# Decay rows of a gated-delta stage: cumulative-sum products against rows spread by DMA, with the mask added on GpSimd

## The chip, the core and the metric

The kernel runs on one core of one Trainium2 chip. The metric is the device time of one execution in microseconds (us), the median of several runs. The engines are PE (TensorE, matmuls), DVE (VectorE), ACT (ScalarE), POOL (GpSimd) and SP (SyncE, which here only starts DMAs).

## The reference

The model is a two-layer encoder step over 1024 prompt tokens and 32 sample tokens, width 1024. Layer 0 mixes tokens with a gated delta rule (8 heads of 128), layer 1 with latent attention; each is followed by a convolutional feed-forward part. The change touches only the chunk step of layer 0:

```python
def gdn_chunk_step(S, inp):
    q, k, v, g, beta = inp
    G = jnp.cumsum(g, axis=-1)
    gam = jnp.exp(jnp.where(incl, G[..., :, None] - G[..., None, :], -jnp.inf))
    kk = jnp.einsum('bhik,bhjk->bhij', k, k)
    a_mat = jnp.where(strict, beta[..., :, None] * kk * gam, 0.0)
    eG = jnp.exp(G)[..., None]
    rhs = jnp.concatenate([beta[..., None] * v, beta[..., None] * k * eG], axis=-1)
    sol = lax.linalg.triangular_solve(jnp.eye(C) + a_mat, rhs, left_side=True, lower=True, unit_diagonal=True)
    u, w = sol[..., :GDN_DV], sol[..., GDN_DV:]
    v_new = u - jnp.einsum('bhck,bhkv->bhcv', w, S)
    qk = jnp.einsum('bhik,bhjk->bhij', q, k) * gam
    o = jnp.einsum('bhck,bhkv->bhcv', q * eG, S) + jnp.einsum('bhij,bhjv->bhiv', qk, v_new)
    k_dec = k * jnp.exp(g_last[..., None] - G)[..., None]
    S_new = jnp.exp(g_last)[..., None, None] * S + jnp.einsum('bhck,bhcv->bhkv', k_dec, v_new)
    return S_new, o
```

G, the running sum of the log decay, is needed in two layouts: with tokens on the partitions (a column per head), and as a row, the same on all partitions, with tokens along the free axis. The row gives exp(G) for the queries and, with the column subtracted and a causal mask added, the decay matrix gam.

## The kernel before

The program has one instruction stream per engine, written out by hand; each engine works in order, and semaphores (`wait_ge`, `then_inc`) join them. First come the input projections with their convolution, whose results go to the DRAM tensor `scr`. Then the recurrent stage works through nine token tiles: tiles 0 to 7 of 128 prompt tokens each and tile 8 of the 32 sample tokens. All else (gate, output projection, feed-forward, attention) follows and is untouched.

In the stage, tile i's triangular matrix is inverted in six levels (four for tile 8), by doubling blocks. `pe_gdn` sets the order on PE: level n of tile i is `pe_pp(i, n)` (L873) and `pe_tn(i, n)` (L887, the last level L889), eight matmuls each, one per head, in two groups of four. ScalarE copies the first product out of PSUM (`act_pp`, L1062), and VectorE subtracts the second and transposes the result (`vec_level`, L1217 and L1221). In between PE does the work of the neighbours: for tile a = i + 1 the transposes of keys and queries to token order (`pe_t1k`, `pe_t1q`, L896), the Gram products (`pe_kk`, `pe_kq`, L941); for tile b = i - 1 the state products (L966, L975, L991, L992, L1000).

The decay row of tile a is made on PE as well. GpSimd copies the log decay g of each head along 128 columns (`pool_gb`, L1290, into SQ[1]); `pe_gb` multiplies it with the triangular constant C_CUM (L924), so that every partition of PSUM holds G as a row; ScalarE takes exp of that (`act_eg`, L1084). `pe_mask` then repeats the product and adds the mask C_NEG (0, or -1e30 above the diagonal) by a product with the identity (L933, L934). `act_gam` (L1098) takes exp of it with the column of -G (GCN) as bias. All of it lies in banks 6 and 7 of PSUM, which `pe_kq` and `pe_ks` also use.

GpSimd also makes the block masks of the levels: `pool_mask(i, n)` (L1313) multiplies the tile's matrix M1 with constant n into AM, and `pe_pp(i, n)` waits for mask n + 1. The squares and sums behind the normalisation of keys are `act_sqk` (L1068) and `vec_red` (L1186); `act_eg` waits for that sum, since it overwrites the squares. GpSimd's order for a tile is:

```python
if a <= LAST:
    pool_gb(p, a)
pool_mask(p, i, 2)
pool_mask(p, i, 3)
if a <= LAST:
    pool_rho(p, a)
for n in range(4, TL[i] + 1):
    pool_mask(p, i, n)
if a <= LAST:
    pool_mask(p, a, 0)
    pool_mask(p, a, 1)
    pool_qe(p, a)
```

SyncE starts no DMA within the stage; its next load of weights waits for the stage's end. ScalarE's queue loads keys, queries and values of later tiles.

Of the kernel before, what the change touches and what calls it, by code (L numbers as in the profile page):

```python
# [16 lines left out]
HEADS = 8  # L17
GT = SEQ // 128
# [90 lines left out]
def build(nc, xT, cT, cB, ws, wada0, wada, par, cst, s0, cs, rows, msk, pckv, pkpe, y, o_gdn, o_gcv, s_gdn, o_fcv, o_ckv, o_kpe):  # L109
# [4 lines left out]
    with ctx:  # L114
# [46 lines left out]
        def phase_memory(start, names):  # L161
            out, o = [], start
            for name, shape, dt in names:
# [27 lines left out]
            + [(n, W8, fp32) for n in ("KF0", "KF1", "KF2", "QE0", "QE1", "QE2", "VF", "SQ0", "SQ1", "VB0", "VB1", "VB2", "GAM",  # L191
                                       "M10", "M11", "AM0", "AM1", "AM2", "UU0", "UU1", "UU2", "TT0", "TT1", "SP0", "PP")])
        KF, QE, VF, SQ, VB, GAM, M1, AM, UU, TT, SP0, PP = (units[0:3], units[3:6], units[6], units[7:9], units[9:12], units[12],
                                                            units[13:15], units[15:18], units[18:21], units[21:23], units[23], units[24])
        KD = phase_memory(RAW_AT, [("KD0", W8, fp32), ("KD1", W8, fp32), ("KD2", W8, fp32)])
        AQ = phase_memory(RAW_AT + 3 * 4096, [("AQ0", W8, fp32), ("AQ1", W8, fp32), ("AQ2", W8, fp32)])
        SS0 = KF[0]


# [34 lines left out]
        for q in (0, 2):  # L234
# [30 lines left out]

        scr = nc.dram_tensor("scr", (QKVB + ZB, 128, T), fp32, kind="Internal").ap()


# [24 lines left out]
            "sqc_rdy", "ss_ps", "rs_rdy", "rb_ps", "og_rdy", "oh_rdy", "ol_rdy", "rb_ev"))  # L293
        ln_g, sum_rdy, mean_ps, cen_rdy, lsq_rdy, var_ps, std_rdy, nrl_rdy, x_rdy = (sem(n) for n in (
            "ln_g", "sum_rdy", "mean_ps", "cen_rdy", "lsq_rdy", "var_ps", "std_rdy", "nrl_rdy", "x_rdy"))
        psf_rdy, uf_ev, cf_ch, cf_rdy, sil_rdy, ft_rdy, fh_rdy, fl_rdy, dn_ps, dn_ev, tlf_rdy = (sem(n) for n in (
# [11 lines left out]
            "v_ld", "t1k_ps", "t1q_ps", "t1v_ps", "sqk_rdy", "sqq_rdy", "ssk_rdy", "ssq_rdy", "rho_rdy", "kd_rdy", "vb_rdy"))  # L308
        gb_rdy, gb_ps, eg_rdy, mask_ps, gam_rdy, kk_ps, m1_rdy, kq_ps, aq_rdy, qe_rdy = (sem(n) for n in (
            "gb_rdy", "gb_ps", "eg_rdy", "mask_ps", "gam_rdy", "kk_ps", "m1_rdy", "kq_ps", "aq_rdy", "qe_rdy"))  # L310
        am_rdy, u_rdy, t_rdy, pp_ps, pp_rdy, tn_ps = (sem(n) for n in ("am_rdy", "u_rdy", "t_rdy", "pp_ps", "pp_rdy", "tn_ps"))
# [508 lines left out]
        LAST = GT  # L820
# [55 lines left out]
        def pe_tn(e, i, n):  # L876
            P = TP[i]
            U = UU[i % 3]
            for g in G2:
                e.wait_ge(u_rdy, uv(i, n, g))  # L880
                e.wait_ge(pp_rdy, lv(i, n, g))
                if n == 0:
                    past(e, uf_rdy, 2 * (i - 1) + g + 1)
                for h in heads(g):
                    out = PS[0:P, 2 + g, (h % 4) * 128:(h % 4) * 128 + P]
                    if n < TL[i] - 1:
                        mm = e.matmul(out, U[0:P, h, 0:P], PP[0:P, h, 0:P], start=True, stop=True)  # L887
                    else:
                        mm = e.matmul(out, PP[0:P, h, 0:P], U[0:P, h, 0:P], start=True, stop=True)  # L889
                mm.then_inc(tn_ps, 1)  # L890
# [26 lines left out]

        def pe_gb(e, i):
            P = TP[i]
            e.wait_ge(gb_rdy, i + 1)  # L920
            past(e, aq_rdy, 2 * i)
            for g in G2:
                for h in heads(g):
                    mm = e.matmul(PS[:, FB_ + g, (h % 4) * 128:(h % 4) * 128 + P], SQ[1][0:P, h, :], con(C_CUM, P, P), start=True, stop=True)  # L924
                mm.then_inc(gb_ps, 1)

        def pe_mask(e, i):
            P = TP[i]
            for g in G2:
                e.wait_ge(eg_rdy, 2 * i + g + 1)  # L930
                for h in heads(g):
                    out = PS[0:P, FB_ + g, (h % 4) * 128:(h % 4) * 128 + P]
                    e.matmul(out, SQ[1][0:P, h, 0:P], con(C_CUM, P, P), start=True, stop=False)  # L933
                    mm = e.matmul(out, con(C_ID, P, P), con(C_NEG, P, P), start=False, stop=True)  # L934
                mm.then_inc(mask_ps, 1)

# [11 lines left out]
        def pe_kq(e, i):  # L948
            if i < 2:
                e.wait_ge(gam_rdy, 8 * (i + 1))  # L950
            else:
                e.wait_ge(s_rdy, 2 * (i - 1))
            pe_gram(e, i, FB_, QE[i % 3], kq_ps)

        def pe_ks(e, i):
            P, S = TP[i], state(i)
            if i < LAST - 1:
                e.wait_ge(gam_rdy, 8 * (i + 3))
            else:
                e.wait_ge(aq_rdy, 2 * (LAST + 1))  # L960
            if i == LAST:
                e.wait_ge(s0_ld, 16)
            past(e, s_rdy, 2 * i)
            for g in G2:
                for h in heads(g):
                    mm = e.matmul(PS[0:P, FB_ + g, (h % 4) * 128:(h % 4) * 128 + 128], KF[i % 3][:, h, 0:P], S[:, h, :], start=True, stop=True)  # L966
                mm.then_inc(ks_ps, 1)

        def pe_ur(e, i):
            P = TP[i]  # L970
            for g in G2:
                e.wait_ge(uf_rdy, 2 * i + g + 1)
                e.wait_ge(r_rdy, 2 * i + 2)
                for h in heads(g):
                    mm = e.matmul(PS[0:P, FB_ + g, (h % 4) * 128:(h % 4) * 128 + 128], UU[i % 3][0:P, h, 0:P], VB[i % 3][0:P, h, :], start=True, stop=True)  # L975
                mm.then_inc(ur_ps, 1)
# [25 lines left out]

        def pe_gdn(e):
            pe_t1k(e, 0)
            pe_gb(e, 0)
            pe_t1q(e, 0)
            pe_mask(e, 0)
            pe_kk(e, 0)
            pe_kq(e, 0)
            pe_t1v(e, 0)  # L1010
            for i in range(GT + 1):
                a, b = i + 1, i - 1
                for n in range(TL[i]):
# [9 lines left out]
                    pe_tn(e, i, n)  # L1023
                    if n == 0 and a <= LAST:
                        pe_gb(e, a)
                    if n == 1 and a <= LAST:
                        pe_mask(e, a)
                    if n == 2 and b >= 0:
# [41 lines left out]
        def act_kd(a, i):  # L1070
            P = TP[i]
            past(a, sn_ps, 2 * (i - 2))
            for h in range(HEADS):
                ins = a.activation(KD[i % 3][0:P, h, :], PS[0:P, FA + h // 4, (h % 4) * 128:(h % 4) * 128 + 128], ACT.Identity,
                                   scale=EKD[0:P, 8 * i + h:8 * i + h + 1])
                if h % 4 == 3:
                    ins.then_inc(kd_rdy, 1)

        def act_eg(a, i):
            P = TP[i]  # L1080
            a.wait_ge(ssk_rdy, i + 1)
            for g in G2:
                a.wait_ge(gb_ps, 2 * i + g + 1)
                a.activation(grp(SQ[0], g)[:, :, 0:P], bank(FB_ + g, 128, P), ACT.Exp).then_inc(eg_rdy, 1)  # L1084

        def act_sqq(a, i):
            P = TP[i]
            a.wait_ge(t1q_ps, 2 * i + 2)
            a.wait_ge(mask_ps, 2 * i + 2)
            a.activation(SQ[1][0:P, :, :], two(FA, P), ACT.Square).then_inc(sqq_rdy, 1)  # L1090

        def act_gam(a, i, g):
            P = TP[i]
            a.wait_ge(mask_ps, 2 * i + g + 1)
            past(a, m1_rdy, 2 * i)
            past(a, aq_rdy, 2 * i)
            for h in heads(g):
                a.activation(GAM[0:P, h, 0:P], PS[0:P, FB_ + g, (h % 4) * 128:(h % 4) * 128 + P], ACT.Exp,  # L1098
                             bias=GCN[0:P, 8 * i + h:8 * i + h + 1]).then_inc(gam_rdy, 1)
# [26 lines left out]
        def act_gdn(a):  # L1126
            load_kq(a, 0)
            load_v(a, 0)
            load_kq(a, 1)
            act_sqk(a, 0)  # L1130
            act_kd(a, 0)
# [68 lines left out]
        def vec_init(v, i):  # L1200
            P = TP[i]
            v.wait_ge(am_rdy, am(i, 0) + 1)
            for g in G2:
                v.tensor_tensor(grp(UU[i % 3], g, P)[:, :, 0:P], con(C_ID, P, P).unsqueeze(1).to_broadcast([P, 4, P]),
                                grp(AM[am(i, 0) % 3], g, P)[:, :, 0:P], ALU.subtract).then_inc(u_rdy, 1)
            for g in G2:
                v.wait_ge(u_rdy, uv(i, 0, g))
                v.transpose(grp(TT[i % 2], g, P)[:, :, 0:P], grp(UU[i % 3], g, P)[:, :, 0:P]).then_inc(t_rdy, 1)

        def vec_level(v, i, n):  # L1210
            P = TP[i]
            U, W = UU[i % 3], TT[i % 2]
            for g in G2:
# [72 lines left out]

        def pool_gb(p, i):
            P = TP[i]
            past(p, ssq_rdy, i)
            p.tensor_copy(SQ[1][0:P, :, :], BETAG[0:P, i, 0:8].unsqueeze(2).to_broadcast([P, 8, 128])).then_inc(gb_rdy, 1)  # L1290

# [31 lines left out]
        def pool_gdn(p):  # L1323
            pool_gb(p, 0)
            pool_rho(p, 0)
# [3 lines left out]
            for i in range(GT + 1):  # L1329
                a = i + 1  # L1330
                if a <= LAST:
                    pool_gb(p, a)
                pool_mask(p, i, 2)
# [1042 lines left out]
        def _(sp):  # L2376
# [17 lines left out]
            with sp.Fori(1, S_WO // 2) as i:  # L2394
                for u in range(2):
                    load(2 * i + u, u)
            load(S_WO - 1, 0)
            sp.wait_ge(oo_rdy, GT + 1)
            sp.wait_ge(s_rdy, 2 * GT + 2)
# [314 lines left out]
```

## Time and profile before

| | us |
|---|---|
| median of 3 runs (lowest, highest) | 3416.5 (3413.77, 3416.7) |
| the profiled execution | 3419.38 |
| its span, first to last instruction | 3417.2 |
| PE busy in the span | 3177.6 (93%) |
| VectorE, ScalarE, GpSimd busy | 1889.6 (55%), 1062.3 (31%), 942.6 (28%) |

The profiled execution is a run of its own with the profiler on; the 2.2 us between its time and its span lie outside the first and last instruction. Busy shares are means over the whole span, in which the recurrent stage, from about 490 to 905 us, is one part with a pattern of its own; it is read from the order of its instructions.

### The profile page before, as it was taken

How to read it: one execution, taken by the hardware profiler on the slowest of the kernel's cores; microseconds unless marked ns; L12 is line 12 of the kernel's file. 1: busy time of each engine (PE TensorE's matmuls, PEld its weight loads, DVE VectorE, ACT ScalarE, POOL GpSimd, SP SyncE). 2: the span in 40 equal slices, each digit the busy share in tenths (PEclk: the TensorE clock that was granted, in tenths of full speed). 3: DMA queues.
4: the chain of work that ended last, by engine and by line, in shares of the span. 5: the costliest groups of instructions: out<-in, count | busy, mean ns of one | idle time of the engine just before them, and what ended most of it. 6: DMA issues, size and time to landing. Idle time of an engine off the chain costs nothing. (4 is left out here: it accounts for less than half of the span.)

```text
span 3417.2 us, 51854 instructions
## 1 busy us (share of the span) xinstructions
PE 3177.6 (93%) x19337; PEld 2949.3 (86%) x19337; DVE 1889.6 (55%) x2852; ACT 1062.3 (31%) x1961; POOL 942.6 (28%) x673
## 2 busy tenths in 40 slices
PE   5999988999799999999999988989799999999996
PEld 2999978999568999999998776767689999999994
DVE  3999966566233645555456754434336545545555
ACT  1222223444213522222222643333326222222224
POOL 0322215555032422222222212010124322222222
PEclk8999999999779999999999999999999999999998
DMA  4444641110211111111111020000211111111111
GB/s 202 168 167 162 214 146 38 33 38 19 99 57 37 34 47 43 43 46 46 43 43 43 26 72 25 32 26 26 77 37 35 46 48 44 43 43 49 43 37 52
DMA packets 83909, 216.12 MB, mean 63 GB/s; under 512 B 9224, under 2 KB 40712, under 8 KB 82640
## 3 DMA queue, kind: packets, MB, share of 16 engines
q1 hardware_dynamic: 32928, 122.84, 10.4%
q10 hardware_dynamic: 50864, 91.67, 8.1%
q8 instruction: 79, 1.29, 0.2%
q14 instruction: 38, 0.31, 0.0%
HBM read 185.78 MB, written 28.71 MB: 63 GB/s over the span
## 5 line engine op out<-in xcount | busy, mean ns | idle before, releaser
L338 PE MATMUL PS<-HH,WH 128*128 128x354 f32 (+1 forms) x3528 | 1161.4, 329 | 80.3 <-issue 23.2
L342 PE MATMUL PS<-HH,WL 128*128 128x354 f32 (+1 forms) x3528 | 1152.9, 327 | 0.0
L341 PE MATMUL PS<-HL,WH 128*128 128x354 f32 (+1 forms) x3528 | 1152.2, 327 | 0.0
L334 POOL TENSOR_TENSOR WL<-RAW,WH 128x1024 fp32r<-128x1024 f32 x193 | 508.4, 2634 | 1116.1 <-ACT WH L329 1116.1
L338 PEld LDWEIGHTS PS<-HH,WH 128*128 128x128 f32 x3528 | 672.1, 190 | 96.9 <-issue 81.4
L341 PEld LDWEIGHTS PS<-HL,WH 128*128 128x128 f32 x3528 | 672.4, 191 | 2.2
L342 PEld LDWEIGHTS PS<-HH,WL 128*128 128x128 f32 x3528 | 670.6, 190 | 0.0
L1702 DVE SCALAR_TENSOR_TENSOR X<-PS,ADA,X 128x354 f32<-128x354 f32 (+1 forms) x704 | 329.6, 490 | 437.5 <-PE PS L342 436.8
L329 ACT ACTIVATE WH<-RAW 128x1024 fp32r<-128x1024 f32 x199 | 211.0, 1060 | 553.4 <-PE PS L338 553.1
L338 PE MATMUL PS<-FH,WH 128*128 128x354 f32 (+1 forms) x960 | 326.0, 340 | 9.9 <-DVE X L1702 9.8
L1677 DVE SCALAR_TENSOR_TENSOR CF<-UF,PSF,CF 128x1060 f32<-128x1060 f32 x176 | 333.7, 1952 | 0.0
L341 PE MATMUL PS<-FL,WH 128*128 128x354 f32 (+1 forms) x960 | 311.4, 324 | 0.0
L342 PE MATMUL PS<-FH,WL 128*128 128x354 f32 (+1 forms) x960 | 310.8, 324 | 0.0
L338 PEld LDWEIGHTS PS<-FH,WH 128*128 128x128 f32 x960 | 180.6, 188 | 29.7 <-DVE X L1702 13.7
L756 DVE CUSTOM_DVE_ANT_0 PS<-ADR,CB 128x1024 f32<-128x1024 f32 x144 | 182.9, 1270 | 5.7 <-DMA ADR<-wada 1.3
L342 PEld LDWEIGHTS PS<-FH,WL 128*128 128x128 f32 x960 | 181.9, 190 | 0.0
L341 PEld LDWEIGHTS PS<-FL,WH 128*128 128x128 f32 x960 | 181.2, 189 | 0.0
L1674 DVE TENSOR_SCALAR CF<-UF,PSF 128x1060 f32<-128x1060 f32 x88 | 65.2, 782 | 204.4 <-ACT UF L1538 183.4
L1535 ACT ACTIVATE UF<-PS,PSF 128x354 f32<-128x354 f32 x176 | 91.8, 552 | 200.1 <-PE PS L342 194.8
L1313 POOL TENSOR_TENSOR AM<-M,CST 128x1024 f32<-128x1024 f32 (+1 forms) x61 | 135.1, 2227 | 67.6 <-PE PS L873 60.7
L1542 ACT ACTIVATE CF<-CF,PSF 128x1060 f32<-128x1060 f32 x42 | 49.7, 1183 | 313.2 <-DVE CF L1677 313.2
L1627 POOL COPY TLF<-UF 128x4 f32 (+1 forms) x88 | 37.2, 452 | 305.6 <-ACT UF L1538 305.6
(289 smaller groups left out, 4063.5 us busy)
## 6 DMA issues: line engine op xcount, KB each, us to landing
RAW<-ws SPq DMA_DIRECT2D x199, 512.0 KB, 3.2
ADR<-wada ACTq DMA_DIRECT2D x72, 512.0 KB, 4.9
scr<-V ACTq DMA_DIRECT2D x32, 530.0 KB, 3.5
AD<-wada SPq DMA_DIRECT2D x4, 2048.0 KB, 23.7
X<-xT SPq DMA_DIRECT2D x1, 4240.0 KB, 17.0
ZL<-scr ACTq DMA_DIRECT2D x8, 530.0 KB, 3.3
scr<-OH ACTq DMA_DIRECT2D x8, 530.0 KB, 2.7
KF<-scr ACTq DMA_DIRECT2D x8, 512.0 KB, 3.9
```

The lines of the kernel that those rows point to most:

```text
L329: e.activation(WH[u][:, :], RAW[:, u, :], ACT.Copy).then_inc(hi_done, 1)
L334: e.tensor_tensor(WL[u][:, :], RAW[:, u, :], WH[u][:, :].bitcast(fp32), ALU.subtract).then_inc(lo_done, 1)
L338: mm = e.matmul(out, WH[w][:, c:c + 128], mh, start=first, stop=False)
L341: e.matmul(out, WH[w][:, c:c + 128], ml, start=False, stop=False)
L342: return e.matmul(out, WL[w][:, c:c + 128], mh, start=False, stop=last)
L756: ins = v.tensor_tensor_reduce(out=PS[:, B_ADA:B_ADA + 2, :].rearrange("p b c -> p (b c)"), in0=ADR[:, 3 * u + q, :], in1=CB[:, st, :], sc ...
L1313: p.tensor_tensor(AM[x % 3][0:P, :, 0:P], M1[i % 2][0:P, :, 0:P], con(C_MASK + n, P, P).unsqueeze(1).to_broadcast([P, 8, P]), ALU.mult).th ...
L1535: a.activation(UF[:, half, GAP + c0:GAP + c0 + cw], src[:, 0:cw], ACT.Identity, bias=bias).then_inc(up_ev, 1)
L1542: a.activation(CF[:, 0, :], CF[:, 0, :], ACT.Silu, bias=PSF[:, f, 4:5]).then_inc(sil_rdy, 1)
L1674: ins = v.tensor_scalar(CF[:, half, :], src, w, None, ALU.mult)
L1677: ins = v.scalar_tensor_tensor(CF[:, half, :], src, w, CF[:, half, :], ALU.mult, ALU.add)
L1702: ins = v.scalar_tensor_tensor(X[:, m, a:a + w], PS[:, 6 + k % 2, a - c0:a - c0 + w], ADA[:, s, 2 * KB + m, st:st + 1], X[:, m, a:a + w], ...
```

## The change

The row of G is no longer made on PE for tiles 1 to 8. At the stage's start PE transposes GCN, the column form of -G of all nine tiles (72 columns), in one instruction; ScalarE copies it with the sign turned; SyncE writes the 72 rows to a DRAM tensor, `gsc`, and reads back, for each of tiles 1 to 8, its eight rows of 128 into a new tile GB, the same 4 KB on every partition. `act_eg` takes exp of GB in one instruction; then `pool_gm` adds the mask to GB in place on GpSimd; `act_gam` reads GB. GB takes the place of UU's third buffer in SBUF. Tile 0 keeps the old way. Some waits follow: `pe_kq` and `pe_ks` wait for `aq_rdy` (the bank is read by VectorE) instead of `gam_rdy`.

```diff
         def pe_gdn(e):
+            pe_gt(e)
             pe_t1k(e, 0)
-            pe_gb(e, 0)
+            pe_gb(e)
             pe_t1q(e, 0)
-            pe_mask(e, 0)
+            pe_mask(e)
...
                     pe_tn(e, i, n)
-                    if n == 0 and a <= LAST:
-                        pe_gb(e, a)
-                    if n == 1 and a <= LAST:
-                        pe_mask(e, a)
                     if n == 2 and b >= 0:
                         pe_ks(e, b)
...
+        def pe_gt(e):
+            e.transpose(PS[0:8 * (GT + 1), 3, 0:128], GCN[:, :], ident).then_inc(ab_ps, 1)
...
+        def act_gt(a):
+            a.wait_ge(ab_ps, 3)
+            a.activation(GTR[0:8 * (GT + 1), :], PS[0:8 * (GT + 1), 3, 0:128], ACT.Copy, scale=-1.0).then_inc(gx, 1)
+
         def act_eg(a, i):
             P = TP[i]
             a.wait_ge(ssk_rdy, i + 1)
+            if i:
+                a.wait_ge(gb_ld, 16 * i)
+                a.activation(SQ[0][:, :, 0:P], GB[:, :, 0:P], ACT.Exp).then_inc(eg_rdy, 2)
+                return
...
         def act_sqq(a, i):
             P = TP[i]
             a.wait_ge(t1q_ps, 2 * i + 2)
-            a.wait_ge(mask_ps, 2 * i + 2)
+            if i:
+                a.wait_ge(ssq_rdy, i)
+            else:
+                a.wait_ge(gb_ps, 4)
...
         def act_gam(a, i, g):
             P = TP[i]
-            a.wait_ge(mask_ps, 2 * i + g + 1)
+            if i:
+                a.wait_ge(gb_rdy, i + 1)
+            else:
+                a.wait_ge(gb_ps, 2 + g + 1)
...
+                src = GB[0:P, h, 0:P] if i else PS[:, FB_ + g, (h % 4) * 128:(h % 4) * 128 + 128]
...
         def vec_init(v, i):
             P = TP[i]
             v.wait_ge(am_rdy, am(i, 0) + 1)
+            past(v, ur_ps, 2 * (i - 1))
...
-        def pool_gb(p, i):
+        def pool_gb(p):
+            p.tensor_copy(SQ[1][:, :, :], BETAG[:, 0, 0:8].unsqueeze(2).to_broadcast([128, 8, 128])).then_inc(gb_rdy, 1)
+
+        def pool_gm(p, i):
             P = TP[i]
-            past(p, ssq_rdy, i)
-            p.tensor_copy(SQ[1][0:P, :, :], BETAG[0:P, i, 0:8].unsqueeze(2).to_broadcast([P, 8, 128])).then_inc(gb_rdy, 1)
+            p.wait_ge(eg_rdy, 2 * i + 2)
+            p.tensor_tensor(GB[0:P, :, 0:P], GB[0:P, :, 0:P], con(C_NEG, P, P).unsqueeze(1).to_broadcast([P, 8, P]), ALU.add).then_inc(gb_rdy, 1)
...
                 a = i + 1
                 if a <= LAST:
-                    pool_gb(p, a)
+                    pool_gm(p, a)
                 pool_mask(p, i, 2)
                 pool_mask(p, i, 3)
...
             load(S_WO - 1, 0)
+            sp.wait_ge(gx, 9)
+            sp.dma_start(gsc, GTR[0:8 * (GT + 1), :]).then_inc(gt_st, 16)
+            sp.wait_ge(gt_st, 16)
+            for i in range(1, GT + 1):
+                if i > 1:
+                    sp.wait_ge(gam_rdy, 8 * i)
+                sp.dma_start(GB[:, :, :], gsc[8 * i:8 * i + 8, :].rearrange("h t -> (h t)").partition_broadcast(128)).then_inc(gb_ld, 16)
             sp.wait_ge(oo_rdy, GT + 1)
```

The order of instructions on GpSimd, from the scaling of tile 1's queries (QE) on; the two AM rows are masks 2 and 3 of tile 1. Before:

```order
L1321 TENSOR_TENSOR QE_99<-QE_99,SQ_102 128x1024 [waits kq_ps,t1q_ps,eg_rdy]
L1290 COPY SQ_103<-BETAG 128x1024 [waits ssq_rdy]
L1313 TENSOR_TENSOR AM_110<-M_109,CST 128x1024 [waits pp_ps,m1_rdy]
L1313 TENSOR_TENSOR AM_111<-M_109,CST 128x1024 [waits u_rdy,m1_rdy]
L1296 TENSOR_SCALAR SSE<-SSA 128x8 [waits ssk_rdy]
```

and with the change:

```order
L1342 TENSOR_TENSOR QE_99<-QE_99,SQ_102 128x1024 [waits kq_ps,t1q_ps,eg_rdy]
L1311 TENSOR_TENSOR GB<-GB,CST 128x1024 [waits eg_rdy]
L1334 TENSOR_TENSOR AM_110<-M_109,CST 128x1024 [waits pp_ps,m1_rdy]
L1334 TENSOR_TENSOR AM_111<-M_109,CST 128x1024 [waits u_rdy,m1_rdy]
L1317 TENSOR_SCALAR SSE<-SSA 128x8 [waits ssk_rdy]
```

The copy into SQ is replaced, in its place, by the mask addition on GB, which waits for the exponential of tile 2's decay rows (`eg_rdy`).

The order on PE over levels 0 and 1 of tile 1 (KF_97 and QE_100 are tile 2's keys and queries). Before, with the first two of 16 mask rows:

```order
L873 MATMUL PS<-TT_117,AM_112 128x128 x8
L896 MATMUL PS<-CST,KF_97 128x128 x8
L887 MATMUL PS<-PP,UU_114 128x128 x8
L924 MATMUL PS<-CST,SQ_103 128x128 x8
L873 MATMUL PS<-TT_117,AM_110 128x128 x8
L896 MATMUL PS<-CST,QE_100 128x128 x8
L887 MATMUL PS<-PP,UU_114 128x128 x8
L933 MATMUL PS<-CST,SQ_103 128x128
L934 MATMUL PS<-CST 128x128
```

and with the change:

```order
L876 MATMUL PS<-TT_117,AM_112 128x128 x8
L901 MATMUL PS<-CST,KF_97 128x128 x8
L892 MATMUL PS<-PP,UU_114 128x128 x8
L876 MATMUL PS<-TT_117,AM_110 128x128 x8
L901 MATMUL PS<-CST,QE_100 128x128 x8
L892 MATMUL PS<-PP,UU_114 128x128 x8
L876 MATMUL PS<-TT_117,AM_111 128x128 x8
L946 MATMUL PS<-KF_97 128x128 x8
```

The groups of L924 and of L933 with L934 are gone, and level 1's first product stands right behind level 0's second.

## Rows read from the trace of the kernel before

**Rows 1.** Busy time by engine, 600 to 640 us; columns as headed.

```profile
core 0: us, PE busy (x) PEld busy (x) DVE busy (x) ACT busy (x) POOL busy (x), PEclk, DMA share, GB/s
600.00:640.00 40.00, 39.70 (x354) 39.40 (x353) 24.06 (x51) 16.01 (x42) 23.40 (x13) 1.00 0.13 35
```

**Rows 2.** PE in order of time, tile 2: start us, us, engine line, operands, half-matmuls.

```profile
602.59 1.95 PE L873 MATMUL PS<-TT,AM 128*128 128x128 f32 x16
...
607.04 1.95 PE L924 MATMUL PS<-CST,SQ 128*128 128x128 f32 x16
...
608.82 1.95 PE L873 MATMUL PS<-TT,AM 128*128 128x128 f32 x16
...
613.81 0.39 PE L933 MATMUL PS<-CST,SQ 128*128 128x128 f32 x2
...
617.38 1.95 PE L873 MATMUL PS<-TT,AM 128*128 128x128 f32 x16
...
619.17 1.95 PE L941 MATMUL PS<-KF 128*128 128x128 f32 x16
```

**Rows 3.** GpSimd in order of time, tile 2.

```profile
602.93 2.36 POOL L1321 TENSOR_TENSOR QE<-QE,SQ 128x1024 f32<-128x1024 f32 x1 [13.05 <-PE PS L941]
605.22 1.04 POOL L1290 COPY SQ<-BETAG 128x1024 f32<-128x1024 f32 x1
606.22 4.69 POOL L1313 TENSOR_TENSOR AM<-M,CST 128x1024 f32<-128x1024 f32 x2
...
614.72 7.14 POOL L1313 TENSOR_TENSOR AM<-M,CST 128x1024 f32<-128x1024 f32 x3
...
647.52 2.35 POOL L1321 TENSOR_TENSOR QE<-QE,SQ 128x1024 f32<-128x1024 f32 x1 [13.04 <-PE PS L941]
```

**Rows 4.** ScalarE and VectorE in order of time, tile 2.

```profile
605.45 1.02 ACT L1068 ACTIVATE SQ<-PS 128x1024 f32<-128x1024 f32 x1 [0.27 <-PE PS L896]
...
609.02 1.18 DVE L1186 TENSOR_REDUCE SSA<-SQ 128x8 f32<-128x1024 f32 x1
610.23 1.09 ACT L1084 ACTIVATE SQ<-PS 128x512 f32<-128x512 f32 x2 [1.69 <-DVE SSA L1186]
```

**Rows 5.** Instructions of line 924: count, duration min/median/max in ns.

```profile
L924 PE MATMUL PS<-CST,SQ x144: 271/275/421, 497.3 to 831.8; 128*128 128x128 f32 x128, 32*128 32x32 f32 x16
```

**Rows 6.** PE in order of time, tile 7, with tile 8's decay products.

```profile
825.57 1.95 PE L873 MATMUL PS<-TT,AM 128*128 128x128 f32 x16
...
830.11 1.97 PE L924 MATMUL PS<-CST,SQ 32*128 32x32 f32 x16
832.00 2.05 PE L873 MATMUL PS<-TT,AM 128*128 128x128 f32 x16
...
836.64 0.24 PE L933 MATMUL PS<-CST,SQ 32*32 32x32 f32 x2
...
837.77 2.05 PE L873 MATMUL PS<-TT,AM 128*128 128x128 f32 x16
839.75 0.69 PE L941 MATMUL PS<-KF 128*32 128x32 f32 x16
```

**Rows 7.** Instructions of line 1313, GpSimd's level masks: min/median/max in ns.

```profile
L1313 POOL TENSOR_TENSOR AM<-M,CST x61: 712/2362/2378, 510.2 to 868.0; 128x1024 f32<-128x1024 f32 x56, 32x256 f32<-32x256 f32 x5
```

**Rows 8.** PE in order of time, tile 0, levels 3 and 4.

```profile
545.20 2.07 PE L887 MATMUL PS<-PP,UU 128*128 128x128 f32 x16
...
549.35 2.07 PE L887 MATMUL PS<-PP,UU 128*128 128x128 f32 x16
```

**Rows 9.** Busy time by engine around the start of tile 0; columns as in rows 1.

```profile
511.70:518.90 7.20, 0.01 (x1) 0.00 (x0) 6.28 (x4) 1.85 (x8) 7.20 (x4) 0.71 0.29 74
518.90:524.20 5.30, 5.26 (x25) 5.29 (x25) 0.49 (x1) 1.20 (x2) 4.80 (x3) 0.50 0.01 3
```

**Rows 10.** PE in order of time, start of tile 0.

```profile
518.94 3.75 PE L873 MATMUL PS<-TT,AM 128*128 128x128 f32 x16 [7.23 <-DVE TT L1208]
...
524.20 2.30 PE L887 MATMUL PS<-PP,UU 128*128 128x128 f32 x16
526.33 1.95 PE L924 MATMUL PS<-CST,SQ 128*128 128x128 f32 x16
```

**Rows 11.** DMA issues: KB each, median us from issue to landing.

```profile
KF<-scr ACTq DMA_DIRECT2D x8, 512.0 KB, 3.9
```

More of the change, by code:

```diff
@@ L191, in build @@
             + [(n, W8, fp32) for n in ("KF0", "KF1", "KF2", "QE0", "QE1", "QE2", "VF", "SQ0", "SQ1", "VB0", "VB1", "VB2", "GAM",
-                                       "M10", "M11", "AM0", "AM1", "AM2", "UU0", "UU1", "UU2", "TT0", "TT1", "SP0", "PP")])
-        KF, QE, VF, SQ, VB, GAM, M1, AM, UU, TT, SP0, PP = (units[0:3], units[3:6], units[6], units[7:9], units[9:12], units[12],
-                                                            units[13:15], units[15:18], units[18:21], units[21:23], units[23], units[24])
+                                       "M10", "M11", "AM0", "AM1", "AM2", "UU0", "UU1", "GB", "TT0", "TT1", "SP0", "PP")])
+        KF, QE, VF, SQ, VB, GAM, M1, AM, UU, GB, TT, SP0, PP = (units[0:3], units[3:6], units[6], units[7:9], units[9:12], units[12],
+                                                            units[13:15], units[15:18], units[18:20], units[20], units[21:23], units[23],
+                                                            units[24])
         KD = phase_memory(RAW_AT, [("KD0", W8, fp32), ("KD1", W8, fp32), ("KD2", W8, fp32)])
@@ L197, in build @@
         SS0 = KF[0]
+        GTR = TT[1][:, 0, :]
         ZL, SQC, OG, RS8, ROWS = phase_memory(FREE, [
@@ L266, in build @@
         scr = nc.dram_tensor("scr", (QKVB + ZB, 128, T), fp32, kind="Internal").ap()
+        gsc = nc.dram_tensor("gsc", ((GT + 1) * HEADS, 128), fp32, kind="Internal").ap()
         x_ld, par_ld, c_ld = sem("x_ld"), sem("par_ld"), sem("c_ld")
@@ L293, in build @@
             "sqc_rdy", "ss_ps", "rs_rdy", "rb_ps", "og_rdy", "oh_rdy", "ol_rdy", "rb_ev"))
-        ln_g, sum_rdy, mean_ps, cen_rdy, lsq_rdy, var_ps, std_rdy, nrl_rdy, x_rdy = (sem(n) for n in (
-            "ln_g", "sum_rdy", "mean_ps", "cen_rdy", "lsq_rdy", "var_ps", "std_rdy", "nrl_rdy", "x_rdy"))
+        sum_rdy, mean_ps, cen_rdy, lsq_rdy, var_ps, std_rdy, nrl_rdy, x_rdy = (sem(n) for n in (
+            "sum_rdy", "mean_ps", "cen_rdy", "lsq_rdy", "var_ps", "std_rdy", "nrl_rdy", "x_rdy"))
         psf_rdy, uf_ev, cf_ch, cf_rdy, sil_rdy, ft_rdy, fh_rdy, fl_rdy, dn_ps, dn_ev, tlf_rdy = (sem(n) for n in (
@@ L308, in build @@
             "v_ld", "t1k_ps", "t1q_ps", "t1v_ps", "sqk_rdy", "sqq_rdy", "ssk_rdy", "ssq_rdy", "rho_rdy", "kd_rdy", "vb_rdy"))
-        gb_rdy, gb_ps, eg_rdy, mask_ps, gam_rdy, kk_ps, m1_rdy, kq_ps, aq_rdy, qe_rdy = (sem(n) for n in (
-            "gb_rdy", "gb_ps", "eg_rdy", "mask_ps", "gam_rdy", "kk_ps", "m1_rdy", "kq_ps", "aq_rdy", "qe_rdy"))
+        gb_rdy, gb_ps, eg_rdy, gb_ld, gt_st, gam_rdy, kk_ps, m1_rdy, kq_ps, aq_rdy, qe_rdy = (sem(n) for n in (
+            "gb_rdy", "gb_ps", "eg_rdy", "gb_ld", "gt_st", "gam_rdy", "kk_ps", "m1_rdy", "kq_ps", "aq_rdy", "qe_rdy"))
         am_rdy, u_rdy, t_rdy, pp_ps, pp_rdy, tn_ps = (sem(n) for n in ("am_rdy", "u_rdy", "t_rdy", "pp_ps", "pp_rdy", "tn_ps"))
@@ L877, in pe_tn @@
             P = TP[i]
-            U = UU[i % 3]
+            U = UU[i % 2]
             for g in G2:
@@ L883, in pe_tn @@
                     past(e, uf_rdy, 2 * (i - 1) + g + 1)
+                    if i == 0:
+                        e.wait_ge(gx, 9)
                 for h in heads(g):
@@ L916, in pe_t1v, with pe_gb, pe_mask @@
             pe_to_tokens(e, i, VF, FA, t1v_ps)
[L918 to L921, printed above, removed]
+        def pe_gb(e):
+            e.wait_ge(gb_rdy, 1)
             for g in G2:
                 for h in heads(g):
-                    mm = e.matmul(PS[:, FB_ + g, (h % 4) * 128:(h % 4) * 128 + P], SQ[1][0:P, h, :], con(C_CUM, P, P), start=True, stop=True)
+                    mm = e.matmul(PS[:, FB_ + g, (h % 4) * 128:(h % 4) * 128 + 128], SQ[1][:, h, :], con(C_CUM), start=True, stop=True)
                 mm.then_inc(gb_ps, 1)
-        def pe_mask(e, i):
-            P = TP[i]
+        def pe_mask(e):
             for g in G2:
-                e.wait_ge(eg_rdy, 2 * i + g + 1)
+                e.wait_ge(eg_rdy, g + 1)
                 for h in heads(g):
[L932 to L935, printed above, removed]
+                    out = PS[:, FB_ + g, (h % 4) * 128:(h % 4) * 128 + 128]
+                    e.matmul(out, SQ[1][:, h, :], con(C_CUM), start=True, stop=False)
+                    mm = e.matmul(out, ident, con(C_NEG), start=False, stop=True)
+                mm.then_inc(gb_ps, 1)
+        def pe_gt(e):
+            e.transpose(PS[0:8 * (GT + 1), 3, 0:128], GCN[:, :], ident).then_inc(ab_ps, 1)
         def pe_gram(e, i, b, rhs, done):
@@ L948, in pe_kq @@
         def pe_kq(e, i):
-            if i < 2:
-                e.wait_ge(gam_rdy, 8 * (i + 1))
+            if i == 0:
+                e.wait_ge(gam_rdy, 8)
+            elif i == 1:
+                e.wait_ge(aq_rdy, 2)
             else:
@@ L956, in pe_ks @@
             P, S = TP[i], state(i)
[L957 to L960, printed above, removed]
+            e.wait_ge(aq_rdy, 2 * min(i + 2, LAST + 1))
             if i == LAST:
@@ L974, in pe_ur @@
                 for h in heads(g):
-                    mm = e.matmul(PS[0:P, FB_ + g, (h % 4) * 128:(h % 4) * 128 + 128], UU[i % 3][0:P, h, 0:P], VB[i % 3][0:P, h, :], start=True, stop=True)
+                    mm = e.matmul(PS[0:P, FB_ + g, (h % 4) * 128:(h % 4) * 128 + 128], UU[i % 2][0:P, h, 0:P], VB[i % 3][0:P, h, :], start=True, stop=True)
                 mm.then_inc(ur_ps, 1)
@@ L1081, in act_eg @@
             a.wait_ge(ssk_rdy, i + 1)
+            if i:
+                a.wait_ge(gb_ld, 16 * i)
+                a.activation(SQ[0][:, :, 0:P], GB[:, :, 0:P], ACT.Exp).then_inc(eg_rdy, 2)
+                return
             for g in G2:
-                a.wait_ge(gb_ps, 2 * i + g + 1)
-                a.activation(grp(SQ[0], g)[:, :, 0:P], bank(FB_ + g, 128, P), ACT.Exp).then_inc(eg_rdy, 1)
+                a.wait_ge(gb_ps, g + 1)
+                a.activation(grp(SQ[0], g), bank(FB_ + g), ACT.Exp).then_inc(eg_rdy, 1)
         def act_sqq(a, i):
@@ L1097, in act_gam @@
             for h in heads(g):
-                a.activation(GAM[0:P, h, 0:P], PS[0:P, FB_ + g, (h % 4) * 128:(h % 4) * 128 + P], ACT.Exp,
+                src = GB[0:P, h, 0:P] if i else PS[:, FB_ + g, (h % 4) * 128:(h % 4) * 128 + 128]
+                a.activation(GAM[0:P, h, 0:P], src, ACT.Exp,
                              bias=GCN[0:P, 8 * i + h:8 * i + h + 1]).then_inc(gam_rdy, 1)
@@ L1129, in act_gdn @@
             load_kq(a, 1)
+            act_gt(a)
             act_sqk(a, 0)
@@ L1202, in vec_init @@
             v.wait_ge(am_rdy, am(i, 0) + 1)
+            past(v, ur_ps, 2 * (i - 1))
             for g in G2:
-                v.tensor_tensor(grp(UU[i % 3], g, P)[:, :, 0:P], con(C_ID, P, P).unsqueeze(1).to_broadcast([P, 4, P]),
+                v.tensor_tensor(grp(UU[i % 2], g, P)[:, :, 0:P], con(C_ID, P, P).unsqueeze(1).to_broadcast([P, 4, P]),
                                 grp(AM[am(i, 0) % 3], g, P)[:, :, 0:P], ALU.subtract).then_inc(u_rdy, 1)
@@ L1207, in vec_init @@
                 v.wait_ge(u_rdy, uv(i, 0, g))
-                v.transpose(grp(TT[i % 2], g, P)[:, :, 0:P], grp(UU[i % 3], g, P)[:, :, 0:P]).then_inc(t_rdy, 1)
+                v.transpose(grp(TT[i % 2], g, P)[:, :, 0:P], grp(UU[i % 2], g, P)[:, :, 0:P]).then_inc(t_rdy, 1)
         def vec_level(v, i, n):
             P = TP[i]
-            U, W = UU[i % 3], TT[i % 2]
+            U, W = UU[i % 2], TT[i % 2]
             for g in G2:
@@ L1323, in pool_gdn @@
         def pool_gdn(p):
-            pool_gb(p, 0)
+            pool_gb(p)
             pool_rho(p, 0)
```

## The prediction

> **What bounds the kernel now.** I read the views from the stage inwards. The change touches the recurrent stage alone, about 490 to 905 us of the span, so the first view is the busy time of a stretch in its middle [rows 1]: the matrix engine PE is busy 39.70 of 40 us at full granted clock, while VectorE has 24.06, ScalarE 16.01 and GpSimd 23.40. PE is the bound there, and a matmul taken away is worth its time only if PE's next instruction is free to start.
>
> The second view, PE in order of time through one token tile, gives the rhythm [rows 2]. Names of mine: pp(n) is the first product of level n (L873), tn(n) the second (L887), kk the product of keys with keys (L941). Eight matmuls of 128x128 take 1.79 us (kk is 1.79 after pp(2): 619.17 - 617.38). Between tn(0) and pp(1) stands the cumulative-sum product for the next tile (607.04 to 608.82, 1.78 us), and between tn(1) and pp(2) its repetition with the mask (613.81 to 617.38, 3.57 us). There is almost no gap.
>
> The third view is GpSimd in the same tile [rows 3]. A tile lasts 44.59 us (602.93 to 647.52). GpSimd scales the queries (2.36 us), copies the decay into a wide tile (1.04) and makes two level masks, together 4.69 us from 606.22. The first of them ends near 608.57, and pp(1), which reads it, starts at 608.82. So this mask is finished only just in time, and no idle time betrays it: such nearly critical work is what to look for here.
>
> The fourth view is ScalarE and VectorE just after [rows 4]: the squares of the next tile's keys at 605.45, their sum from 609.02 for 1.18 us, hence to 610.20, and only then, at 610.23, the exponential of the decay rows ("EG"), 1.09 us in two halves.
>
> **The change part by part.**
>
> *Removed from PE.* 144 half-matmul records on L924 are 72 matmuls in nine tiles [rows 5]; the change keeps the first tile's. Seven full tiles lose 1.78 + 3.57 = 5.35 us each, 37.5 us together. Tile 8 has 32 tokens, and its two pieces cost about 1.9 and 1.1 us [rows 6]: 832.00 - 830.11, and 837.77 - 836.64. Gross relief: 40.5 us.
>
> *Removed from and added to GpSimd.* The 1.04 us copy goes and the mask addition (pool_gm) comes, **in the same place: ahead of the two level masks of the running tile**, as the GpSimd excerpt shows. It is a two-input operation on 128x1024 like the masks: 2.36 us median [rows 7]. Bounds from that row: 0.71 (the small form) to 2.38; I take 2.36, the same shape and engine. The duration is the smaller matter. pool_gm adds in place, so it waits for EG, which reads the unmasked rows. EG waits for the sum that ends at 610.20. The old copy waited for nothing late and ran at 605.22. GpSimd runs in order, so the mask for pp(1), whose own inputs were ready long before, now queues behind that wait.
>
> Worked out with the tile of [rows 2, 3, 4]: sum done 610.20; EG, now one instruction of 128x1024, 610.23 to 611.25 (1.02, as the square of that size takes); pool_gm and one mask 4.69 (the pair of [rows 3]); about 0.3 for hand-overs (my estimate; VectorE to ScalarE took 0.03 here). pp(1) starts near 616.25 instead of 608.82, **7.43 us late**. Nothing before that can shift EG: squares, level 0 and the sum are as they were. PE, without the cumulative product, stands idle from 607.04 to 616.25, 9.2 us.
>
> *After the wait.* The second mask ends near 618.4 and the chain of small operations that forms rho (3.8 us before: from the end of the mask pair, 610.91, to the next masks at 614.72 [rows 3]) near 622.2. pp(2) needs the one and kk's reader on VectorE the other; by the next lines pp(2) starts near 624 and kk near 626, so both have some 4 us to spare and cost nothing. With no mask product between tn(1) and pp(2), PE also waits for VectorE's subtraction and transpose: first-tile levels that have nothing in between took 549.35 - 545.20 = 4.15 us where two groups of eight need 3.58 [rows 8], so 0.57 us per tile.
>
> *The clock.* In the stretch before tile 0, PE was idle 7.2 us; the mean granted clock of that stretch was 0.71 and that of the next, busy one 0.50, 1.2 GHz [rows 9]. The same three groups that follow our wait (pp, eight transposes, tn) then took 526.33 - 518.94 = 7.39 us [rows 10], against 607.04 - 602.59 = 4.45 at full clock [rows 2]. The idle time here is longer, so I take 7.39; 4.45 is the other bound.
>
> *Sum of a tile.* Before, pp(1) to kk: 619.17 - 608.82 = 10.35 us. After: 7.39 + 0.57 + 1.79 = 9.75. With the 7.43 in front: 7.43 + 9.75 - 10.35 = **+6.83 us**, seven times: 47.8. For the one with tile 8 next, EG (about 0.5) and pool_gm (0.71 [rows 7]) are small: pp(1) comes 7.61 + 0.5 + 0.71 + 2.35 + 0.3 = 11.5 us after pp(0) instead of 832.00 - 825.57 = 6.43, 5.1 late; before, pp(1) to kk took 839.75 - 832.00 = 7.75 [rows 6], so 5.1 + 9.75 - 7.75 = +7.1. From kk on every engine's order is the old one. **Total +54.9 us.** With the clock held: 7.43 + 6.81 - 10.35 = +3.89 and 5.1 + 6.81 - 7.75 = +4.2, total +31.4.
>
> *Costed at nothing.* The eight row loads (512 KB each) and one store, on SyncE's queue. A load of that size landed in 3.9 us [rows 11]; each is released when the tile before has formed its decay matrix, about when kk is done (619.17), and wanted at the next EG, 610.23 + 44.59 = 654.8; PE's idle time does not shorten that. SyncE has nothing else to issue in the stage: the slab load behind the loop waits for the stage's end anyway. The one transpose and copy at the start lie under the first key load (3.9 us; half a us if bare). UU with two buffers waits for a product that PE issues one level earlier. The exponentials of the decay matrix read SBUF instead of PSUM, at the same size. ScalarE's second square no longer waits for PE's mask product, but kk, for which it works, is now held by PE's lateness.
>
> A rule against the rows: [rows 10] have the group of tn, right behind eight transposes, last 526.33 - 524.20 = 2.13 us, so the clock rose in time for most of it. The Trainium skill (TensorE: Matmul & The Clock Gate, Part 4: PE-mode transpose) says that transposes do not count as PE activity for the clock in the way matmuls do. By that, tn(1) would run slow as well.
>
> **Sum against the runs.** The profiled execution took 3419.38 us; +54.9 gives 3474.3. It lies 2.9 above the median of the runs (3416.5), so against these I give 3471.4, say 3471.
>
> **Rivals.**
>
> 1. *The clock holds* through 9.2 us of idle time, or the low level costs little: +31.4, 3448. Against it: [rows 9]. Chance 0.09.
> 2. *The low clock lasts through tn(1)*: 3.58 (twice 1.79) instead of 2.13, 1.45 us times 8 on top of 54.9, +66.5, 3483. Against it: [rows 10], where the same pieces recovered. Chance 0.08. (This is what the skill's sentence on transposes would do.)
> 3. *PE's relief counts*, the other side. Place: pp(1)'s mask. If it were ready when tn(0) ends, PE would lose only two waits of 0.57 per tile: 40.5 - 8 x 1.14 = 31 us saved, 3385. It decides at the time of pp(1): break-even is 608.82 + 10.35 - 6.81 = 612.4, so pool_gm would have to start by about 607.5, before the sum that it waits for has begun (609.02). For it: PE is the bound [rows 1]. Against it: the order on GpSimd. Chance 0.04.
> 4. *The row loads are late*: 128 partitions read the same 4 KB, which no row shows. ScalarE then waits in EG, with level 1's copies for PE queued behind. Slack is some 33 us against 3.9; a load of 40 us would add about 7 us seven times to the forecast, 3520. Chance 0.03.
> 5. *No change* within noise, several misjudged parts cancelling: 0.02.
>
> **How the numbers follow.** The forecast itself has 0.74. The range takes in the held clock and the long low clock, with a few us for hand-overs at each end: 3442 to 3492; rivals 3 and 4 are left out. About 0.2% (7 us) is what a measurement of this kernel tells from no change. Faster by more: rival 3, 0.04. Same: 0.02. Slower: the rest, 0.94.
>
> **What would show it.** In the profile after: GpSimd's mask addition with idle time in front of it, ended by ScalarE's EG; PE idle some 9 us in front of L876 once per tile, ended by GpSimd's AM; granted clock of the stage's stretches well below 1.00; a tile of about 51.4 us instead of 44.6; no wait of ScalarE for the row loads. A tile near 48.5 us means rival 1; no long PE wait at L876 means that the step of the queued mask is wrong, and with it the sign.

## The result, and the profile after

The changed kernel takes 3466.55 us (median of 4 runs, 3466.23 to 3469.47) against 3416.6 before: ratio 1.015, 95% interval 1.0132 to 1.0167. The spans of the two profiled executions are 3464.1 and 3417.2 us, 46.9 apart. Beside other runs later it was 3467.55 against 3417.99, ratio 1.0147 (1.013 to 1.0164).

The busy time in the stretch of [rows 1], in the profile after:

```profile
600.00:640.00 40.00, 29.26 (x238) 28.62 (x238) 19.58 (x40) 15.37 (x36) 19.98 (x11) 0.87 0.16 44
```

PE fell from 39.70 to 29.26 us of 40 and its granted clock from 1.00 to 0.87, with fewer matmuls to do. The table of waits over the stage (who waited for whom; us in total, times, longest) says where it now stands:

```profile
PE PS L876 <- POOL AM L1334: 69.0, 8, 8.9
POOL GB L1311 <- ACT SQ L1089: 55.3, 8, 13.1
```

Once per tile PE waits 8.9 us for GpSimd's mask, and GpSimd's mask addition waits for ScalarE's exponential. All engines in order of time, the tile of [rows 2 to 4]:

```profile
612.61 1.95 PE L876 MATMUL PS<-TT,AM 128*128 128x128 f32 x16
...
619.04 1.18 DVE L1203 TENSOR_REDUCE SSA<-SQ 128x8 f32<-128x1024 f32 x1
620.30 1.06 ACT L1089 ACTIVATE SQ<-GB 128x1024 f32<-128x1024 f32 x1 [1.74 <-issue]
621.44 2.34 POOL L1311 TENSOR_TENSOR GB<-GB,CST 128x1024 f32<-128x1024 f32 x1 [6.12 <-ACT SQ L1089]
623.73 4.65 POOL L1334 TENSOR_TENSOR AM<-M,CST 128x1024 f32<-128x1024 f32 x2
626.13 3.78 PE L876 MATMUL PS<-TT,AM 128*128 128x128 f32 x16 [8.90 <-POOL AM L1334]
...
629.70 1.45 PE L901 MATMUL PS<-CST,QE 128*128 128x128 f32 x8
...
630.99 1.95 PE L892 MATMUL PS<-PP,UU 128*128 128x128 f32 x16
...
632.87 2.43 PE L876 MATMUL PS<-TT,AM 128*128 128x128 f32 x16
...
635.14 1.95 PE L946 MATMUL PS<-KF 128*128 128x128 f32 x16
```

Read it downwards: sum, exponential, mask addition, first level mask, and only then pp(1), 13.52 us after pp(0) (626.13 - 612.61) where it was 6.23 [rows 2]. The length of tiles 2 and 6 is read from GpSimd's scaling of the queries, as in [rows 3]:

```profile
612.95 2.37 POOL L1342 TENSOR_TENSOR QE<-QE,SQ 128x1024 f32<-128x1024 f32 x1 [13.05 <-PE PS L946]
...
663.49 2.37 POOL L1342 TENSOR_TENSOR QE<-QE,SQ 128x1024 f32<-128x1024 f32 x1 [13.05 <-PE PS L946]
...
816.49 2.36 POOL L1342 TENSOR_TENSOR QE<-QE,SQ 128x1024 f32<-128x1024 f32 x1 [13.06 <-PE PS L946]
...
867.64 2.36 POOL L1342 TENSOR_TENSOR QE<-QE,SQ 128x1024 f32<-128x1024 f32 x1 [13.04 <-PE PS L946]
```

50.54 and 51.15 us instead of 44.59. The row loads were not late; they landed as fast as other loads of their size (median us, last column):

```profile
GB<-gsc SPq DMA_DIRECT2D x8, 512.0 KB, 3.6
```

### The profile page after: what moved, and what is told of

Read it like the earlier page. It is cut to its first block and busy times, and to the rows that moved or that the text cites. A ratio compares the mean times of both kernels' runs of the same rounds, so it can differ in the third digit from the quotient of the medians.

```text
span 3464.1 us, 51088 instructions
## 1 busy us (share of the span) xinstructions
PE 3156.8 (91%) x18954; PEld 2925.1 (84%) x18954; DVE 1889.3 (55%) x2852; ACT 1067.4 (31%) x1954; POOL 949.5 (27%) x673
## 5 line engine op out<-in xcount | busy, mean ns | idle before, releaser
L876 PE MATMUL PS<-TT,AM 128*128 128x128 f32 (+1 forms) x832 | 116.8, 298 | 78.3 <-POOL AM L1334 69.2
L876 PEld LDWEIGHTS PS<-TT,AM 128*128 128x128 f32 (+1 forms) x832 | 107.6, 210 | 83.7 <-POOL AM L1334 70.8
```

What stands on the lines that cost most here:

```text
L876: mm = e.matmul(PS[0:P, g, (h % 4) * 128:(h % 4) * 128 + P], AM[am(i, n + 1) % 3][0:P, h, 0:P], TT[i % 2][0:P, h, 0:P], start=True, stop=True)
```

## The experiments

The theory: level masks that were ready to be made queue on in-order GpSimd behind an instruction that waits late. The rivals: the decay rows themselves, their loads or the addition's own time cost it; or PE's relief was worth nothing.

**The masks first.** On GpSimd in the changed kernel:

```diff
+                pool_mask(p, i, 2)
+                pool_mask(p, i, 3)
                 if a <= LAST:
                     pool_gm(p, a)
-                pool_mask(p, i, 2)
-                pool_mask(p, i, 3)
```

> The changed kernel with one thing moved: on GpSimd the two level masks of the running tile (2 and 3) come before the mask addition of the next tile, as nothing but the order on that engine made them wait. Theory (masks queued behind a late wait): the first product of level 1 starts about 5 us after that of level 0 instead of 13.5; the relief of PE then counts in part, some 3 us per tile, since ScalarE's copies for level 1 still stand behind its exponential of the decay rows, which waits for the sum of squares: about 3395 us, faster than the kernel before (3417). Rival (the cost lies in the row loads, in GpSimd's 2.3 us for the addition itself, or in reading SBUF): the time stays above 3440. Rival (PE's relief is worth nothing, something else sets the tile): 3417.

Measured: 3396.29 us, ratio to before 0.9935 (0.9918 to 0.9951). The order of three instructions on one engine turns +1.5% into -0.65%. All that the change adds is still there, so neither the addition's time nor the loads were the loss. PE and ScalarE in order of time:

```profile
599.00 1.95 PE L876 MATMUL PS<-TT,AM 128*128 128x128 f32 x16
...
604.06 2.05 PE L876 MATMUL PS<-TT,AM 128*128 128x128 f32 x16 [0.45 <-POOL AM L1334]
...
606.69 1.06 ACT L1089 ACTIVATE SQ<-GB 128x1024 f32<-128x1024 f32 x1 [1.75 <-issue]
607.65 1.06 ACT L1063 ACTIVATE PP<-PS 128x512 f32<-128x512 f32 x2
...
608.37 2.02 PE L892 MATMUL PS<-PP,UU 128*128 128x128 f32 x16 [1.39 <-ACT PP L1063]
```

pp(1) starts 5.06 us after pp(0) (604.06 - 599.00); the next wait, 1.39 us, is for ScalarE's copies behind its exponential. It comes once per tile, in the table of waits of this kernel:

```profile
PE PS L892 <- ACT PP L1063: 10.6, 8, 1.5
```

**The late wait alone, in the kernel before.** No decay rows by DMA here; only `pool_rho`, which waits for the same sum of squares, is moved ahead of the masks:

```diff
+                if a <= LAST:
+                    pool_rho(p, a)
                 pool_mask(p, i, 2)
                 pool_mask(p, i, 3)
-                if a <= LAST:
-                    pool_rho(p, a)
```

> The kernel before, with one thing moved: on GpSimd the small chain that forms rho for the next tile, which waits for the sum of squares, comes ahead of the level masks 2 and 3 of the running tile. No decay rows by DMA and no mask addition here, PE does all its products. Theory (any late wait ahead of those masks costs this): mask 2 ends near 13.8 us after the tile's first product instead of 6.1, the first product of level 1 starts 7.7 us late, with about 2 us more for the low clock: +9.5 us per tile, about 3490 us. Rival (the loss of the changed kernel comes from the decay rows themselves or their loads): 3417 us, unchanged.

Measured: 3500.89 us, ratio 1.0245 (1.0228 to 1.0262). The same wait appears without any of the change, on PE in order of time:

```profile
622.92 1.95 PE L873 MATMUL PS<-TT,AM 128*128 128x128 f32 x16
...
636.73 3.78 PE L873 MATMUL PS<-TT,AM 128*128 128x128 f32 x16 [7.41 <-POOL AM L1313]
...
643.75 0.39 PE L933 MATMUL PS<-CST,SQ 128*128 128x128 f32 x2
```

pp(1) comes 13.81 us after pp(0), as expected; the total is 11 us more than expected. In this tile the three groups behind the wait (pp(1), eight transposes, tn(1)) took 643.75 - 636.73 = 7.02 us, 2.57 more than the 4.45 of the full clock, where about 2 were reckoned, and in later tiles more. The loss lies in these tiles: the time from pp(0) to kk grew by 9.2 to 10.2 us per tile, 78.6 in eight tiles, and the spans of the two profiled executions are 3496.8 - 3417.2 = 79.6 apart.

**PE kept busy during the wait.** 36 matmuls without a reader, in the changed kernel:

```diff
+        def pe_fill(e, a):
+            e.wait_ge(aq_rdy, 2 * a)
+            for r in range(FILL):
+                e.matmul(PS[:, FB_ + r % 2, 0:128], ident, con(C_CUM), start=True, stop=True)
...
                     pe_tn(e, i, n)
+                    if n == 0 and a <= LAST:
+                        pe_fill(e, a)
```

> The changed kernel with 36 extra matmuls on PE, whose results nobody reads, between the second product of level 0 and the first of level 1 of tiles 0 to 7: 36 times 0.223 is 8.0 us, inside the 8.9 us that PE waits there for GpSimd's mask. If the low clock after the idle time costs 2.3 us per tile (6.74 us against 4.45 for the three groups behind the wait), this comes out some 17 us below the changed kernel, about 3449 us, with granted clock near 1.00. Rival (the clock costs nothing, as other engines set that stretch): 3466 us, as the changed kernel, or more.

Measured: 3448.87 us, ratio to before 1.009 (1.0073 to 1.0107), 17.7 us less than the changed kernel's 3466.55. The wait for the mask is still there, but the stretch at 600 to 640 us has full clock (1.00, the third number from the end), and the three groups take 627.96 - 623.32 = 4.64 us:

```profile
600.00:640.00 40.00, 37.28 (x328) 36.60 (x327) 23.08 (x49) 16.55 (x38) 22.29 (x12) 1.00 0.14 40
```

```profile
614.23 8.20 PE L943 MATMUL PS<-CST 128*128 128x128 f32 x72
623.32 2.05 PE L877 MATMUL PS<-TT,AM 128*128 128x128 f32 x16 [0.88 <-POOL AM L1342]
...
627.96 2.43 PE L877 MATMUL PS<-TT,AM 128*128 128x128 f32 x16
```

So of the changed kernel's 50 us some 18 were the low clock. The rest is the wait (69.0 us in the table above) and a few us of smaller gaps, less the work that PE is spared (40.5 us in the prediction's count).

**The next wait: ScalarE's order.** From the masks-first version, `act_eg` moved behind the copies of level 1:

```diff
                         act_kd(a, na)
-                        act_eg(a, na)
                     if n == 1 and na <= LAST:
+                        act_eg(a, na)
                         act_sqq(a, na)
```

> As the run with the masks first, and on ScalarE the exponential of the next tile's decay rows moved behind the two copies of level 1's first product. Theory (in-order ScalarE holds PE's second product of level 1 by about 1.6 us): level 1 passes faster, but the mask addition and then rho come no earlier, and rho holds VectorE's next matrix, so of 1.6 us only some 0.5 per tile stays: about 3391 us. Rival (ScalarE's order did not matter): as the run with the masks first. Rival (rho is not late): 3383 us.

Measured: 3392.81 us, ratio 0.9928 (0.9912 to 0.9945). This is 3.5 us below the masks-first version, within the spread of the runs, so the trace has to decide: PE's wait for ScalarE's copies at tn(1) is gone, and pp(1) to pp(2) takes 4.64 us in tile 2 instead of 6.27. As expected rho is the next wait, in the table of waits of this kernel; with the masks first it was 4.7 us:

```profile
DVE M L1213 <- POOL RHO L1322: 16.2, 7, 2.4
```

**rho before the norm.** On top of that, in `pool_rho` the multiplication that finishes RHO comes before the power for NN, and `act_vb` waits for NN's own signal:

```diff
-            a.wait_ge(rho_rdy, i + 1)
+            a.wait_ge(rs_ch, 3 * i + 3)
...
+            p.wait_ge(rs_ch, 3 * i + 2)
+            p.tensor_tensor(RHO[0:P, c], RHO[0:P, c], BETAG[0:P, i, 8:16], ALU.mult).then_inc(rho_rdy, 1)
+            p.tensor_tensor(NN[0:P, c], SSE[0:P, :], EXPO[0:P, 8:16], ALU.pow).then_inc(rs_ch, 1)
-            p.tensor_tensor(NN[0:P, c], SSE[0:P, :], EXPO[0:P, 8:16], ALU.pow)
-            p.wait_ge(rs_ch, 2 * i + 2)
-            p.tensor_tensor(RHO[0:P, c], RHO[0:P, c], BETAG[0:P, i, 8:16], ALU.mult).then_inc(rho_rdy, 1)
```

> As the run with the later exponential, and within GpSimd's chain for the next tile the part that VectorE's matrix waits for (rho) is finished before the other power (the norm), whose reader, ScalarE's scaling of values, gets a signal of its own. Theory (in that run rho, not PE, set the end of level 2: VectorE waited 2.3 us for it per tile): 1.6 us earlier rho takes about 1 us per tile off, some 7 us in all: about 3385 us. Rival (VectorE's work behind it, or GpSimd's masks, are the next bound at once): 3391 us or a little under.

Measured: 3384.65 us, ratio 0.9903 (0.9886 to 0.9919), the best version. The same row of its table:

```profile
DVE M L1213 <- POOL RHO L1321: 5.7, 7, 0.9
```

**Masks in idle time.** On top of that, in `pool_gdn`:

```diff
             pool_qe(p, 0)
+            pool_mask(p, 0, 2)
+            pool_mask(p, 0, 3)
             for i in range(GT + 1):
                 a = i + 1
-                pool_mask(p, i, 2)
-                pool_mask(p, i, 3)
                 if a <= LAST:
                     pool_gm(p, a)
...
                 if a <= LAST:
-                    pool_mask(p, a, 0)
-                    pool_mask(p, a, 1)
+                    for n in range(4):
+                        pool_mask(p, a, n)
                     pool_qe(p, a)
```

> As the run with rho early, and masks 2 and 3 of tiles 1 to 8 moved into GpSimd's idle time before the scaling of the queries, which waits 13 us for PE. Theory (the mask for level 1 still comes 0.5 us after PE is ready): 0.1 to 0.5 us per tile, 1 to 4 us in all, about 3382 us. Rival (VectorE's subtraction and transpose bind there anyway, or the earlier masks slow VectorE by working beside its two-input instructions): no change, 3385 us, or slower.

Measured: 3385.56 us, ratio 0.9906 (0.9889 to 0.9922): no gain, the rival. pp(1) starts earlier, 599.69 - 595.15 = 4.54 us after pp(0) instead of 5.06, but its second half is held by VectorE's second subtraction, so the wait changed hands:

```profile
595.15 1.95 PE L876 MATMUL PS<-TT,AM 128*128 128x128 f32 x16
...
599.69 2.43 PE L876 MATMUL PS<-TT,AM 128*128 128x128 f32 x16
...
600.96 0.97 PEld L876 LDWEIGHTS PS<-TT,AM 128*128 128x128 f32 x8 [0.33 <-DVE TT L1235]
```

> The changed kernel itself on the chip of these runs, so that the versions that start from it are compared beside it: 3466 us, 1.5% above the kernel before, by either theory.

Measured beside the last two: 3467.55 us, given above.

## Why the prediction was right

+54.9 us were forecast, about 50 came, with the sign and the mechanism as given. From pp(0) to kk the eight tiles grew by 5.30 to 6.56 us each, 48.6 together, and the spans by 46.9, so nothing of size came from elsewhere. By its steps:

- *The queued mask.* EG began at 620.30, right after the sum (619.04 + 1.18 = 620.22), and took 1.06 us (1.02 forecast), the addition 2.34 (2.36). pp(1) was 13.52 - 6.23 = 7.29 us late (7.43 forecast). Moving the masks alone, and moving only another late instruction ahead of them in the kernel before, both show that this is the cause.
- *The clock.* The idle time did bring the low level; rival 1 falls. But one row, [rows 10], was taken for all tiles. The three groups took 632.87 - 626.13 = 6.74 us in tile 2 and, as the rows below show, 6.13 in tile 0 and 7.36 in tile 6, instead of 7.39. This is the over-sized term: over the eight tiles it makes 4.35 of the 6.3 us between 54.9 and 48.6.
- *Rival 2 falls too.* tn(1), right behind the eight transposes, took 632.87 - 630.99 = 1.88 us in tile 2 and 837.02 - 834.95 = 2.07 in tile 6, near the 1.79 of the full clock and far from 3.58; the transposes themselves took 1.29 us in tile 2 and 1.71 in tile 6. What was drawn from the sentence of the Trainium skill (TensorE: Matmul & The Clock Gate, Part 4: PE-mode transpose) on transposes did not come. Whether transposes alone would raise the clock is not shown: eight matmuls went before them each time.
- *PE's gap behind tn(1).* pp(2) to kk took 635.14 - 632.87 = 2.27 us (1.79 + 0.57 = 2.36 forecast).
- *The sum of a tile.* 7.29 + 9.01 - 10.35 = +5.95 us in tile 2 (6.83 forecast); the tile's own length, 50.54 - 44.59, says the same. Tile 6 has 51.15 - 44.59 = +6.56.
- *Costed at nothing.* The loads took 3.6 us, with no wait for them on ScalarE: EG followed the sum at once. The transpose and copy at the start cost nothing that shows: tile 0's pp(0) starts at 518.81 us, before at 518.94.
- *Rival 3* put PE's relief at 31 us, were the masks on time. With the masks moved and nothing else it was 21.2 us (3417.51 - 3396.29): its sum had no term for the waits that came next, for ScalarE's copies and for rho. With these shortened as well, the best version is 33 us below the kernel before (3417.99 - 3384.65). Whether the same two changes of order would help the kernel before was not run; there VectorE's matrix does not wait for rho.

PE in the changed kernel, pp(1) and pp(2) of tile 0, then of tile 6 with its transposes and tn(1):

```profile
535.23 3.53 PE L876 MATMUL PS<-TT,AM 128*128 128x128 f32 x16 [8.90 <-POOL AM L1334]
...
541.36 2.43 PE L876 MATMUL PS<-TT,AM 128*128 128x128 f32 x16
```

```profile
829.66 3.78 PE L876 MATMUL PS<-TT,AM 128*128 128x128 f32 x16 [8.90 <-POOL AM L1334]
833.24 1.92 PE L901 MATMUL PS<-CST,QE 128*128 128x128 f32 x8
834.95 2.14 PE L892 MATMUL PS<-PP,UU 128*128 128x128 f32 x16
837.02 2.43 PE L876 MATMUL PS<-TT,AM 128*128 128x128 f32 x16
```

## What to carry to other kernels

When work moves from a busy engine to an idle one, look at what stands behind its new place in that engine's order: an instruction that waits late holds everything after it, and work that was ready just in time is lost first, however idle the engine is on average. Put an instruction that waits behind those that are ready, and then follow the wait: it goes to the next in line (here ScalarE's copies, then rho, then VectorE's subtraction). What a step is worth depends on how far behind the next wait stands: 70 us for the masks, 3.5 for ScalarE's order, 8 for rho, nothing for the last. Where PE is the bound, an idle gap costs its length and more: here 8.9 us, and then 1.5 to 2.7 us of matmuls at the low clock behind it.

## What the runs showed of the hardware

The same 8.90 us of waiting on PE cost unequal amounts at the low clock: 6.13 us for the three groups behind it in tile 0, 6.74 in tile 2, 7.36 in tile 6, against 4.64 with the gap filled. What sets the amount in a tile is not shown. Matmuls that nobody reads, 8.2 us of them per tile, made the changed kernel 17.7 us faster. The read of one 4 KB row block by 128 partitions landed in 3.6 us, no slower than the 3.9 us of a load of distinct rows [rows 11].
